# Three changes of order on VectorE, TensorE and ScalarE in a fused decoder layer: a weight split, two small products, and the exponentials of the SSD decays

## The chip, the cores and the metric

The kernel runs as one program on one core of a Trainium2 chip. The metric is the device time of one execution in microseconds. The engines run their own instruction streams in program order and meet through semaphores; in the profile they are called PE (TensorE), DVE (VectorE), ACT (ScalarE), POOL (GpSimd) and SP (SyncE, which issues nearly all transfers).

## What is computed

One decoder layer on 256 tokens of width 1024, all in float32. The parts that matter here, cut from the reference:

```
u    = RMSNorm(x);  proj = u @ w_in
z, xbc, dt_raw, q, k, v, qi, ki, wi, g_ssm, g_att = split(proj)
xbc  = silu(causal_dwconv(xbc));  xs, bm, cm = split(xbc)
dt   = softplus(dt_raw + dt_bias)                      # step sizes
a_cs = cumsum(dt * a)                                  # per chunk of 128 tokens, 32 heads
lmat = exp(where(causal, a_cs[t] - a_cs[s], -inf))     # decays
cb   = einsum('tgn,sgn->tsg', cm, bm)                  # B times C, 4 groups
y    = (cb * lmat) applied to x * dt  + d_skip * x
y_ssm = rms_norm(y * silu(z)) @ w_ssm_out
iscore = sum_h wi_h * relu(qi_h . ki)                  # indexer, 8 heads, keeps 64 keys per query
y_att = attention over the kept keys @ w_att_out
mix  = sigmoid(g_ssm) * y_ssm + sigmoid(g_att) * y_att;  x += mix @ w_mix_out
x += cross_attention(...);  x += mixture_of_experts(...);  out = rms_norm(x)
```

## The kernel before

Every weight matrix of the dense part comes in as "units" of 128 x 2048 floats (1 MB), in one fixed order: `kk`, `tm`, `qi0`, `qi1`, `bc0` to `bc3`, `xs0` to `xs7`, `q0` to `q3`, `z0` to `z7`, `g0` to `g7`, then the output projections. A unit is used in two parts: ScalarE copies it rounded to `hi_w` (line 596, `split_hi_through`), VectorE takes the rest into `lo_w` (line 915, `split_lo_through`), and TensorE makes three products for each block (lines 1480 to 1482). A unit holds two blocks ("steps") of 128 output columns, and a step is 24 products of 128 x 256. `hi_w` is a ring of three units, the raw weights one of five. `split_hi_through(n)` and `split_lo_through(n)` are written into the streams of ScalarE and VectorE by hand and do all units up to n that are not done yet; where one stands says when it runs.

Stage one, the indexer. After `kk` and `tm`, TensorE does the four `qi` steps, two from unit `qi0` and two from `qi1`, and after each of the last three a small product with the keys (`indexer`, line 1558). Before the change VectorE first computes the step sizes `dt` (lines 979 to 1012: some 20 short operations on tiny tiles, each waiting for the one before) and only then comes to the low parts of `qi1` and `bc0`, in the loop over four pairs of index heads.

Stage two, the convolution: 24 steps (8 `bc`, 16 `xs`), n = 0 to 23. For each, ScalarE does the last tap (line 701), VectorE three taps (lines 1072, 1073), ScalarE the SiLU (line 691). A step's PSUM bank is free again when VectorE has done its taps, four steps later the bank is used again. From n = 12 on VectorE also does a round of the top-64 search for each n. B times C is made for groups 0 and 1 after step `xs5` and for groups 2 and 3 after step `xs9` (line 1607, on banks 4 and 5); VectorE takes each group out of its bank with `cb_out`, three instructions, after n = 14, 15, 18 and 19. Groups 2 and 3 use the banks of 0 and 1, so TensorE waits for the `cb_out` before.

Stage three, the gates: 16 blocks b, each with 24 products for a gate step and one pair of SSD heads. In one block:
- TensorE broadcasts the cumulated sums of block b+1 (`cumsum_rows`, line 1685), does the gate step `g{b}`, applies the decayed matrix (line 1649, output `y`), and adds a sum of squares (line 1690).
- VectorE, in its loop over b: `exponents(b + 1)` (lines 1168 to 1170), on even b the low part of the unit two ahead (line 915), then `y_out(b - 1)` (line 1148) and `gated_lo(b - 4)`.
- ScalarE: `decays(b)` (line 772, two exponentials of 128 x 384), then `evac(g{b})`, which on even b first makes the high part of the unit two ahead (line 596) and then copies the gate step out of PSUM, then `square_y(b - 2)` and `gated_hi(b - 3)`.
- GpSimd: two products of decays with B times C (line 570), then `gate_y(b - 1)` (line 558), which waits for `y_out(b - 1)`. In order, so the two products of the next block stand behind it.

After that come the attention and SSM output projections, cross attention, and the mixture of experts, which streams the expert weights in 192 transfers of 1 MB.

Of the kernel before, what the change touches and what calls it, by code (L numbers as in the profile page):

```python
# [60 lines left out]
def hybrid_block(nc, x, mem, norm_mix, w_in, conv_w, conv_b, dt_bias, a_log, d_skip, ssm_norm,  # L61
# [3 lines left out]
    with ctx:  # L65
# [276 lines left out]
        UN = {u[0]: n for n, u in enumerate(units)}  # L342
# [235 lines left out]
        def _(act):  # L578
# [9 lines left out]
            def split_hi_through(n):  # L588

                while split[0] <= min(n, len(units) - 1):  # L590
                    m = split[0]
                    act.wait_ge(landed[m % RING], landed_value(m))
                    if m >= HI_RING:
                        wait_used(act, m - HI_RING)
                    w = unit_len(m)
                    nc.scalar.activation(hi_w[:, m % HI_RING, 0:w], raw_w[:, m % RING, 0:w], ACT.Copy)\  # L596
                        .then_inc(hi_done, 1)
                    split[0] += 1
# [48 lines left out]
            def evac(name, dst, scale=1.0, src=None):  # L647
                n = STEP[name]
                if name in FIRST_STEP:
                    split_hi_through(UN[FIRST_STEP[name]] + 2)  # L650
                act.wait_ge(proj_ready, n + 1)
                src = bank[bank_no[n]][:, 0:SEQ] if src is None else src
                nc.scalar.activation(dst, src, ACT.Copy, scale=scale).then_inc(evac_act, 1)
# [102 lines left out]
            def square_y(b):  # L756
                act.wait_ge(yg_ready, b + 1)
                if b >= 2:
                    act.wait_ge(ssq_mm, b - 1)
                nc.scalar.activation(ysq[:, b % 2, :], ysT[:, b, :], ACT.Square).then_inc(sq_ready, 1)  # L760

            def gated_hi(b):

                act.wait_ge(yg_ready, b + 1)
                nc.scalar.activation(y_hi[:, b, :], ysT[:, b, :], ACT.Copy, scale=sgain[:, b:b + 1])\
                    .then_inc(y_hi_done, 1)

            def decays(b):
                for h in (2 * b, 2 * b + 1):
                    act.wait_ge(seg_ready, h + 1)  # L770
                    sg = seg[:, h % 4, :]
                    nc.scalar.activation(sg, sg, ACT.Exp).then_inc(dec_ready, 1)
# [6 lines left out]
            wait_evac(act, "z15")  # L779
            nc.scalar.activation(zs[:, :, :], zs[:, :, :], ACT.Silu).then_inc(zsilu, 1)  # L780
            evac("g1", gates[:, 1, :])
            for b in range(2, 16):
                decays(b)
                evac(f"g{b}", gates[:, b, :])
                square_y(b - 2)
                if b >= 3:
                    gated_hi(b - 3)
# [42 lines left out]
            for h in range(X_HEADS):  # L830
                for i in range(NT):
                    n = NT * h + i
# [64 lines left out]
        def _(dve):  # L897
            chain = [0]

            def link(ins):  # L900
                chain[0] += 1
                ins.then_inc(dve_chain, 1)
                dve.wait_ge(dve_chain, chain[0])
# [4 lines left out]
            def split_lo_through(n):  # L908

                while split[0] <= min(n, len(units) - 1):  # L910
                    m = split[0]
                    split[0] += 1
                    w = unit_len(m)
                    dve.wait_ge(hi_done, m + 1)
                    tt(lo_w[:, m % RING, 0:w], raw_w[:, m % RING, 0:w], hi_w[:, m % HI_RING, 0:w].bitcast(F32),  # L915
                       ALU.subtract).then_inc(lo_done, 1)
# [58 lines left out]
            dve.wait_ge(prm_in, 16 * N_PRM)  # L975


            dve.wait_ge(prm_tr, 1)
            nc.vector.tensor_copy(prm[:, 0:136], bank[4][:, 0:136]).then_inc(prm_ready, 1)
            tt(wr[:, :, :], wr[:, :, :], bank[4][:, 136:144].unsqueeze(2).to_broadcast([P, KT, 36]), ALU.mult)\  # L980
# [54 lines left out]
            def topk_round(i):  # L1035
                lo, hi = ((0, 128), (128, 384))[i]
                m8 = st[:, 416 + 8 * i:424 + 8 * i]
                link(nc.vector.max(out=m8, in_=isc[:, lo:hi]))
                link(nc.vector.match_replace(out=isc[:, lo:hi], in_to_replace=m8, in_values=isc[:, lo:hi],
                                             imm_value=TAKEN))  # L1040

            def cb_out(g):

                dve.wait_ge(cb_ready, g + 1)
                ps = bank[4 + g % 2]
                tt(cbm[:, g, 0:128], ps[:, 0:128], tri[:, :], ALU.mult)
                nc.vector.tensor_copy(cbm[:, g, 128:256], ps[:, 128:256])
                tt(cbm[:, g, 256:384], ps[:, 256:384], tri[:, :], ALU.mult).then_inc(cb_done, 1)

            def decay_biases():  # L1050

                dve.wait_ge(acs_ready, 1)
                ts_(bias3[:, 0, :], bank[6][:, 0:32], -1.0, None, ALU.mult)
                ts_(bias3[:, 2, :], bank[6][:, 32:64], -1.0, None, ALU.mult)
                nc.vector.tensor_copy(bias3[:, 1, :], bank[6][:, 64:96]).then_inc(acs_done, 1)
                dve.wait_ge(acs_done, 1)
                tt(bias3[:, 1, :], bias3[:, 1, :], bias3[:, 0, :], ALU.add).then_inc(acs_done, 1)
                dve.wait_ge(acs_hi, 1)
                tt(acs_rows[32:64, :], bank[6][32:64, 128:384], acs_rows[32:64, :].bitcast(F32), ALU.subtract)\
                    .then_inc(acs_done, 1)  # L1060
# [3 lines left out]
            for n in range(24):  # L1064
                if n % 2 == 0:
                    split_lo_through(UN["bc0"] + n // 2 + 2)
                dve.wait_ge(conv_tap, n + 1)
                ps, cbuf = bank[bank_no[CONV_0 + n]], cacc[:, n % 4, :]
                ch = n + 16 if n < 8 else n - 8
                for k in (2, 1):  # L1070
                    late = CONV_K - 1 - k
                    link(stt(cbuf[:, late:SEQ], ps[:, 0:SEQ - late], cw[:, k, ch:ch + 1], cbuf[:, late:SEQ], ALU.mult, ALU.add))  # L1072
                stt(cbuf[:, 3:SEQ], ps[:, 0:SEQ - 3], cw[:, 0, ch:ch + 1], cbuf[:, 3:SEQ], ALU.mult, ALU.add)\
                    .then_inc(conv_done, 1)
                if n >= 12:
                    topk_round(n % 2)
                if n == 15:
                    decay_biases()
                if n in (14, 15, 18, 19):
                    cb_out((14, 15, 18, 19).index(n))  # L1080
            for j in range(4):
                split_lo_through(UN["q0"] + j + 2)
                if j < 2:
# [130 lines left out]
            for b in range(8):  # L1214
                n = STEP[f"so{b}"]
# [60 lines left out]
            for h in range(X_HEADS):  # L1276
                for i in range(NT):
                    n = NT * h + i
# [3 lines left out]
                for i in range(NT):  # L1282
                    n = NT * h + i
# [163 lines left out]
            with dve.Fori(0, n_more) as j:  # L1447
                select(j + PAIRS // 2 - 1)
                gathered_out(j + PAIRS // 2 - 1, (4, 5, 4, 5))
                for o in range(2):  # L1450
                    n = 2 * j + PAIRS - 2 + o
# [17 lines left out]
        def _(pe):  # L1469
# [3 lines left out]
            def use_unit(name):  # L1473

                wait_low(pe, UN[name])
                return parts(name)
# [33 lines left out]
            def fm_step(name, w, c0, act_parts, nk=KT):  # L1510

                b = bank_of(name)
                for k in range(nk):
                    last = product(b[:, 0:SEQ], [x[:, k, c0:c0 + P] for x in w], [x[:, k, :] for x in act_parts],
                                   k == 0, k == nk - 1)
                last.then_inc(proj_ready, 1)
# [69 lines left out]
            for b in range(16):  # L1586
                if b % 2 == 0:
                    w = use_unit(f"xs{b // 2}")
                fm_step(f"xs{b}", w, P * (b % 2), u_parts)
                if b == 3:  # L1590

                    pe.wait_ge(dt_ready, 2)
                    mm(bank[6][:, 0:32], tri[:, :], dA[:, 0, :], start=True, stop=True)
                    mm(bank[6][:, 32:64], tri[:, :], dA[:, 1, :], start=True, stop=True)
                    mm(bank[6][:, 64:96], ones[:, :], dA[:, 0, :], start=True, stop=True)
                    for i in range(NT):
                        left = dA_four[:, i, :, :].rearrange("p a h -> p (a h)")
                        last = mm(bank[6][:, P + P * i:2 * P + P * i], left, tri[:, :], start=True, stop=True)
                    last.then_inc(acs_ready, 1)
                if b in (5, 9):  # L1600

                    pe.wait_ge(conv_silu, 8)
                    pe.wait_ge(idx_relu, 4)
                    for g in ((0, 1) if b == 5 else (2, 3)):
                        if g >= 2:
                            pe.wait_ge(cb_done, g - 1)
                        mm(bank[4 + g % 2][:, 0:256], bc[:, g, 0:P], bc[:, 4 + g, :], start=True, stop=True)
                        mm(bank[4 + g % 2][:, 256:384], bc[:, g, P:SEQ], bc[:, 4 + g, P:SEQ], start=True,
                           stop=True).then_inc(cb_ready, 1)
# [389 lines left out]
```

## Time and profile before

| what | us |
|---|---|
| median of 3 runs | 1003.4 (1003.19 to 1004.51) |
| time of the profiled execution | 1004.63 |
| span in that execution, first to last instruction | 1002.9 |
| TensorE busy in the span | 916.0 (91%) |
| VectorE busy | 448.9 (45%) |
| ScalarE busy | 308.4 (31%) |
| GpSimd busy | 107.2 (11%) |
| mean granted TensorE clock | 0.993 of full |

The profiled execution took 1.23 us more than the median. Times in the trace count from the first instruction. An entry such as "[4.24 <-DVE lo_w L915]" says that the engine stood idle for 4.24 us before this instruction, and that what ended the wait was VectorE's instruction of line 915 that writes `lo_w`.

### The profile page before, as it was taken

The numbers are of one execution on the slowest core, as the hardware profiler recorded it, in microseconds if no ns is written. First come the engines' busy times: TensorE is split into PE (matmuls) and PEld (weight loads), VectorE is DVE, ScalarE is ACT, GpSimd is POOL, SyncE is SP. The second block draws the span as 40 slices with busy tenths as digits, with TensorE's granted clock in tenths as the row PEclk, the third lists the DMA queues.
The fourth block names the chain that finished last, engine by engine and source line by source line (L and its number), as shares of the span: only waits on it lengthen the run. The fifth ranks groups of instructions, "written<-read, shape, count | busy, mean of one in ns | idle before, by whom it ended". The sixth has DMA issues, their size and how long they took to land.

```text
span 1002.9 us, 13810 instructions
## 1 busy us (share of the span) xinstructions
PE 916.0 (91%) x5693; PEld 634.6 (63%) x5693; DVE 448.9 (45%) x826; ACT 308.4 (31%) x503; POOL 107.2 (11%) x115
## 2 busy tenths in 40 slices
PE   3899889998999999989898999999999898898886
PEld 3799888898889999879675343434343343433432
DVE  5478997676786765365536121212121121211212
ACT  4355445667558443344323000000000000000002
POOL 1000006964662000000000000000000000000000
PEclk9899999999999999999999999999999999999999
DMA  9445354344326667755258999999999999999994
GB/s 217 151 129 179 121 160 143 111 127 127 126 86 178 200 180 283 252 168 210 84 210 323 420 421 421 422 421 421 421 422 421 422 421 422 421 421 421 421 417 172
DMA packets 111896, 278.01 MB, mean 277 GB/s; under 512 B 14866, under 2 KB 78402, under 8 KB 87770
## 3 DMA queue, kind: packets, MB, share of 16 engines
q1 hardware_dynamic: 111690, 276.61, 73.2%
q8 instruction: 45, 0.74, 0.3%
q10 hardware_dynamic: 144, 0.52, 0.1%
q14 instruction: 17, 0.14, 0.0%
HBM read 276.06 MB, written 1.05 MB: 276 GB/s over the span
## 4 chain that ended last, share of the span: by engine, by line
PE 58%; DMA 12%; DVE 11%; SPq 6%; issue 5%; POOL 3%; ACT 3%; DVEq 0%; POOLq 0%; ACTq 0%
PE bank L1876 14%; PE bank L1480 9%; PE bank L1481 9%; PE bank L1482 9%; DMA moe<-in_w_e_up_dram 8%; PE bank L1907 7%; SPq L385 6%; DVE lo_w L915 3%; DMA moe<-in_w_e_gate_dram 3%; POOL work L570 2%; PE bank L1843 2%; PE bank L1893 2%; ACT hi_w L596 1%; DMA moe<-in_w_e_down_dram 1%; DVE work L1072 1%
## 5 line engine op out<-in xcount | busy, mean ns | idle before, releaser
L1876 PE MATMUL bank<-moe,xg 128*64 128x512 f32 x1024 | 228.5, 595 | 19.1 <-DMA moe<-in_w_e_up_dram 9.0
L1480 PE MATMUL bank<-u_hi,hi_w 128*128 128x256 f32 x632 | 184.8, 292 | 11.3 <-DVE lo_w L915 10.4
L1482 PE MATMUL bank<-u_hi,lo_w 128*128 128x256 f32 x632 | 181.1, 286 | 0.0
L915 DVE TENSOR_TENSOR lo_w<-raw_w,hi_w 128x2048 fp32r<-128x2048 f32 x68 | 155.4, 2290 | 56.1 <-ACT hi_w L596 55.8
L1876 PEld LDWEIGHTS bank<-moe,xg 128*64 128x64 f32 x1024 | 74.7, 137 | 156.0 <-issue 153.4
L1481 PE MATMUL bank<-u_lo,hi_w 128*128 128x256 f32 x568 | 163.2, 287 | 0.0
L596 ACT ACTIVATE hi_w<-raw_w 128x2048 fp32r<-128x2048 f32 x68 | 128.5, 1892 | 31.1 <-PE bank L1482 29.2
L1480 PEld LDWEIGHTS bank<-u_hi,hi_w 128*128 128x128 f32 x632 | 123.7, 196 | 15.1 <-issue 10.1
L1482 PEld LDWEIGHTS bank<-u_hi,lo_w 128*128 128x128 f32 x632 | 123.7, 196 | 0.0
L1907 PE MATMUL bank<-moe,moe_buf 128*64 128x512 f32 x480 | 107.0, 596 | 6.1 <-DVE xg L1406 4.7
L1481 PEld LDWEIGHTS bank<-u_lo,hi_w 128*128 128x128 f32 x568 | 111.5, 196 | 0.0
L873 ACT ACTIVATE y_pair_hi<-bank 128x512 fp32r<-128x512 f32 x32 | 19.1, 597 | 300.0 <-PE bank L1907 280.7
L1907 PEld LDWEIGHTS bank<-moe,moe_buf 128*64 128x64 f32 x480 | 33.9, 137 | 70.3 <-issue 64.3
L1437 DVE TENSOR_TENSOR y_pair_lo<-bank,y_pair_hi 128x512 fp32r<-128x512 f32 x32 | 22.1, 692 | 117.9 <-ACT y_pair_hi L873 117.9
L1426 DVE SCALAR_TENSOR_TENSOR moe_buf<-moe_buf,bank 128x512 f32<-128x512 f32 x16 | 12.0, 748 | 109.0 <-PE bank L1876 109.0
L1414 DVE CAST ST<-bank 128x256 fp32r<-128x256 f32 x16 | 6.8, 425 | 110.2 <-PE bank L1885 110.2
L867 ACT ACTIVATE moe_buf<-bank 128x512 f32<-128x512 f32 x16 | 9.6, 597 | 125.7 <-PE bank L1876 125.7
L1480 PE MATMUL bank<-a_hi,hi_w 128*128 128x256 f32 x128 | 36.9, 288 | 0.0
L1480 PE MATMUL bank<-y_hi,hi_w 128*128 128x256 f32 x128 | 36.3, 284 | 0.0
L1481 PE MATMUL bank<-y_lo,hi_w 128*128 128x256 f32 x128 | 36.2, 283 | 0.0
L1482 PE MATMUL bank<-y_hi,lo_w 128*128 128x256 f32 x128 | 36.2, 283 | 0.0
L1481 PE MATMUL bank<-a_lo,hi_w 128*128 128x256 f32 x128 | 36.2, 283 | 0.0
(310 smaller groups left out, 1373.4 us busy)
## 6 DMA issues: line engine op xcount, KB each, us to landing
moe<-in_w_e_gate_dram SPq DMA_DIRECT2D x64, 1024.0 KB, 26.2
moe<-in_w_e_up_dram SPq DMA_DIRECT2D x64, 1024.0 KB, 26.1
moe<-in_w_e_down_dram SPq DMA_DIRECT2D x64, 1024.0 KB, 26.4
raw_w<-in_w_in_dram SPq DMA_DIRECT2D x34, 1024.0 KB, 5.6
raw_w<-in_w_ssm_out_dram SPq DMA_DIRECT2D x8, 1024.0 KB, 5.8
raw_w<-in_w_xkv_dram SPq DMA_DIRECT2D x8, 1024.0 KB, 5.9
raw_w<-in_w_att_out_dram SPq DMA_DIRECT2D x4, 1024.0 KB, 5.0
raw_w<-in_w_mix_out_dram SPq DMA_DIRECT2D x4, 1024.0 KB, 5.2
```

Of the source, the lines that this page charges most:

```text
L385: sp.dma_start(moe_slot[s][a][:, :].rearrange("p (t n) -> p t n", t=t if by_columns else t // 2), src)\
L570: nc.gpsimd.tensor_tensor(mdec[:, 2 * ((b + 1) % 2) + a, :], seg[:, 2 * (b % 2) + a, :], cbm[:, h // 8, :], ALU.mult).then_inc(m_ready, 1)
L596: nc.scalar.activation(hi_w[:, m % HI_RING, 0:w], raw_w[:, m % RING, 0:w], ACT.Copy)\
L915: tt(lo_w[:, m % RING, 0:w], raw_w[:, m % RING, 0:w], hi_w[:, m % HI_RING, 0:w].bitcast(F32), ALU.subtract).then_inc(lo_done, 1)
L1437: tt(y_pair_lo[:, c, :], bank[2 + c][:, :], y_pair_hi[:, c, :].bitcast(F32), ALU.subtract).then_inc(m_ylo, 1)
L1480: mm(dst, left[0], right[0], start=first, stop=False)
L1481: mm(dst, left[0], right[1], start=False, stop=False)
L1482: return mm(dst, left[1], right[0], start=False, stop=last)
L1843: last = mm(bank[b0 + q % 2][:, 256 * (k % 2):256 * (k % 2) + 256], part[:, i, k, :], S[:, i, :, :], start=(i == 0 and part is xn_hi), sto ...
L1876: last = mm(ps[64 * a:64 * a + 64, :], xg[:, k, P * o + CAP * a:P * o + CAP * a + CAP], w[:, k % (KT // 2), :], start=(k == 0), stop=(k == ...
L1893: last = mm(acc_bank[i][c][:, :], ST[o][:, i, :], y[:, c, :], start=False, stop=False, skip_group_check=True)
L1907: last = mm(bank[2 + c][64 * a:64 * a + 64, :], hT[:, k, CAP * a:CAP * a + CAP], w[:, k % 2, 512 * c:512 * c + 512], start=(k == 0), stop= ...
```

## The change

Three edits:
- VectorE does `split_lo_through(UN["qi1"])`, the low part of unit `qi1`, ahead of the parameter copies and the step sizes.
- B times C of groups 2 and 3 is made after step `xs13` in place of `xs9`, and taken out after n = 21 and 22 in place of 18 and 19.
- On ScalarE `decays` runs one block ahead in the gate stage: `decays(2)` ahead of the loop, and in block b `decays(b + 1)` ahead of `evac(g{b})`, where `decays(b)` stood.

```
             evac("g1", gates[:, 1, :])
+            decays(2)
             for b in range(2, 16):
-                decays(b)
+                if b + 1 < 16:
+                    decays(b + 1)
                 evac(f"g{b}", gates[:, b, :])
                 square_y(b - 2)
                 if b >= 3:
...
             dve.wait_ge(prm_in, 16 * N_PRM)
+            split_lo_through(UN["qi1"])
             dve.wait_ge(prm_tr, 1)
             nc.vector.tensor_copy(prm[:, 0:136], bank[4][:, 0:136]).then_inc(prm_ready, 1)
...
-                if n in (14, 15, 18, 19):
-                    cb_out((14, 15, 18, 19).index(n))
+                if n in (14, 15, 21, 22):
+                    cb_out((14, 15, 21, 22).index(n))
...
-                if b in (5, 9):
+                if b in (5, 13):
                     pe.wait_ge(conv_silu, 8)
                     pe.wait_ge(idx_relu, 4)
```

## Rows read from the trace of the kernel before

**Rows 1.** The page: the chain that ended last by engine, and DMA share in 40 slices.
```profile
DMA  9445354344326667755258999999999999999994
...
PE 58%; DMA 12%; DVE 11%; SPq 6%; issue 5%; POOL 3%; ACT 3%; DVEq 0%; POOLq 0%; ACTq 0%
```

**Rows 2.** Waits of PE, 0 to 420 us: total, times, longest.
```profile
PE bank L1649 <- POOL work L570: 5.4, 6, 1.5
PE bank L1607 <- DVE cbm L1048: 3.5, 2, 3.1
```

**Rows 3.** Timeline of PE around the third indexer step: start, duration, instruction, idle before.
```profile
39.69 0.60 PE L1558 MATMUL bank<-ki,qiT 64*128 64x256 f32 x4
44.52 0.58 PE L1480 MATMUL bank<-u_hi,hi_w 128*128 128x256 f32 x1 [4.24 <-DVE lo_w L915]
...
50.70 0.39 PE L1480 MATMUL bank<-u_hi,hi_w 128*128 128x256 f32 x1
...
54.63 0.38 PE L1480 MATMUL bank<-u_hi,hi_w 128*128 128x256 f32 x1
```

**Rows 4.** Windows: length, busy PE, PEld, DVE, ACT, POOL; clock, DMA, GB/s.
```profile
44.50:47.00 2.50, 2.48 (x11) 2.48 (x12) 2.46 (x3) 0.00 (x0) 0.00 (x0) 0.50 0.00 0
...
100.00:125.00 25.00, 21.49 (x162) 20.89 (x161) 23.99 (x55) 10.82 (x17) 0.00 (x0) 0.93 0.40 122
125.00:150.00 25.00, 21.81 (x180) 21.29 (x180) 24.09 (x52) 12.43 (x17) 0.00 (x0) 1.00 0.52 164
```

**Rows 5.** Timeline of ACT: the high part of unit `qi1`.
```profile
28.80 1.90 ACT L596 ACTIVATE hi_w<-raw_w 128x2048 fp32r<-128x2048 f32 x1
```

**Rows 6.** Timeline of DVE: parameters, step sizes, two low parts, last index heads.
```profile
32.56 0.30 DVE L979 COPY prm<-bank 128x136 f32<-128x136 f32 x1 [9.16 <-PE bank L1551]
...
35.78 0.42 DVE L986 COPY small_tm<-bank 128x256 f32<-128x256 f32 x1 [2.35 <-PE bank L1576]
...
42.18 4.49 DVE L915 TENSOR_TENSOR lo_w<-raw_w,hi_w 128x2048 fp32r<-128x2048 f32 x2
...
59.57 0.87 DVE L1028 SCALAR_TENSOR_TENSOR isc<-work,small_tm,isc 128x128 f32<-128x128 f32 x2 [1.80 <-ACT work L677]
```

**Rows 7.** Timeline of PE where the convolution stage ends.
```profile
147.42 0.63 PE L1622 MATMUL bank<-ident,ysT 128*128 128x128 f32 x4 [0.83 <-DVE xdt L1093]
```

**Rows 8.** Timeline of PE in the gate stage (L1685 broadcasts, L1649 is `y`).
```profile
254.43 0.59 PE L1685 MATMUL bank<-acs_rows,head_sel 128*128 128x256 f32 x2
...
263.50 0.58 PE L1685 MATMUL bank<-acs_rows,head_sel 128*128 128x256 f32 x2
...
271.88 0.66 PE L1649 MATMUL bank<-work,xdt 128*64 128x256 f32 x4 [0.38 <-POOL work L570]
...
273.03 0.58 PE L1685 MATMUL bank<-acs_rows,head_sel 128*128 128x256 f32 x2
...
309.25 0.66 PE L1649 MATMUL bank<-work,xdt 128*64 128x256 f32 x4 [0.74 <-POOL work L570]
```

**Rows 9.** Timeline of DVE in block 6 of the gate stage.
```profile
264.12 0.35 DVE L1168 TENSOR_SCALAR work<-bank,pos_all 128x128 f32<-128x128 f32 x1 [1.60 <-PE bank L1685]
...
265.42 0.35 DVE L1170 TENSOR_SCALAR work<-bank,pos_all 128x128 f32<-128x128 f32 x1
...
266.20 2.29 DVE L915 TENSOR_TENSOR lo_w<-raw_w,hi_w 128x2048 fp32r<-128x2048 f32 x1 [0.43 <-ACT hi_w L596]
...
268.41 0.47 DVE L1148 SCALAR_TENSOR_TENSOR ysT<-ysT,prm,bank 128x256 f32<-128x256 f32 x1
```

**Rows 10.** Timeline of ACT in block 6.
```profile
263.44 0.93 ACT L772 ACTIVATE work<-work 128x384 f32<-128x384 f32 x2
264.27 1.90 ACT L596 ACTIVATE hi_w<-raw_w 128x2048 fp32r<-128x2048 f32 x1
```

**Rows 11.** Timeline of POOL in block 6: `gate_y(5)`.
```profile
268.96 0.92 POOL L558 TENSOR_TENSOR ysT<-ysT,zs 128x256 f32<-128x256 f32 x1 [2.94 <-DVE ysT L1148]
```

**Rows 12.** Timeline of PE at a wait in a later stage.
```profile
435.86 0.50 PE L1480 MATMUL bank<-hi_w,u_hi 128*128 128x512 f32 x1 [2.36 <-DVE xres L1235]
```

More of the change, by code:

```diff
@@ L781, in _ @@
             evac("g1", gates[:, 1, :])
+            decays(2)
             for b in range(2, 16):
-                decays(b)
+                if b + 1 < 16:
+                    decays(b + 1)
                 evac(f"g{b}", gates[:, b, :])
@@ L975, in _ @@
             dve.wait_ge(prm_in, 16 * N_PRM)
+            split_lo_through(UN["qi1"])
             dve.wait_ge(prm_tr, 1)
@@ L1078, in _ @@
                     decay_biases()
-                if n in (14, 15, 18, 19):
-                    cb_out((14, 15, 18, 19).index(n))
+                if n in (14, 15, 21, 22):
+                    cb_out((14, 15, 21, 22).index(n))
             for j in range(4):
@@ L1599, in _ @@
                     last.then_inc(acs_ready, 1)
-                if b in (5, 9):
+                if b in (5, 13):
                     pe.wait_ge(conv_silu, 8)
```

## The prediction, written before the changed kernel ran

> **What bounds the kernel now.** I read the page first, then the waits of TensorE, then timelines of single stages. The chain that ended last is TensorE for 58% of the span, VectorE for 11%, GpSimd for 3%, and transfers with their issue for 18% [rows 1]. The reader is to see two halves there: from slice 22 of 40 on (about 530 us) the 16 DMA engines are full, and that is the stream of expert weights; ahead of it they never are for long [rows 1]. All three edits lie ahead of 320 us. The expert loads start behind steps of the projections that follow the gate stage, so a shift of the gate stage's end moves the start of that stream, and the end of the kernel, by the same amount. I count every microsecond at the end of the gate stage fully.
>
> The waits of TensorE then say where time ahead of 320 us is not TensorE's own. Three places belong to this change: a wait for a low part in the indexer [rows 3], a wait for `cb_out` [rows 2], and six waits for GpSimd's products in the gate stage, 5.4 us in all [rows 2]. Each looks like a gain of its size for one edit. Whether it is must be read from what else is late at that place, so I take them one by one.
>
> **The low part of `qi1` ahead of the step sizes.** TensorE ends the first indexer product at 40.29 (39.69 + 0.60) and starts the third `qi` step at 44.52; the idle time before it is put down to VectorE's `lo_w` [rows 3]. VectorE does that low part at 42.18, right behind the step sizes, as one of two that together take 4.49 [rows 6]. Its input, the high part, is there at 30.70 (28.80 + 1.90) [rows 5]. In the new order VectorE starts it at about 30.8 and, at half of 4.49 (2.2 us), ends near 33.0. The parameter copy that began at 32.56 slips by 0.5; it had waited 9.16 us for TensorE [rows 6]. Behind it stands the copy of 35.78, which had 2.35 us of idle time before it [rows 6], so the step sizes start when they did. The move costs VectorE nothing here.
>
> TensorE can then go on at 40.29: 4.23 us are won. More comes with them. After the stop the granted clock is 0.50, the 1.2 GHz level, in the window from 44.50 [rows 4]; the third `qi` step and its indexer product take 6.18 us (44.52 to 50.70), the fourth with the same work 3.93 (50.70 to 54.63) [rows 3]. Without the stop the third should take 3.93 too, another 2.25. Together 6.48 us.
>
> Does the rest follow? VectorE's last index heads at 59.57 waited 1.80 us for ScalarE, which waited for TensorE's last indexer product [rows 6], so this string moves with TensorE. What VectorE must do up to there fits: `bc0`'s low part ends near 44.4 (42.18 + 2.25), and it then has two more pairs of heads and one low part (under 2 us and 2.2 us each) before the last pair, which now may start at 53.1 (59.57 - 6.48): 44.4 + 1.7 + 1.9 + 2.2 + 1.9 = 52.1. One microsecond to spare. The convolution loop behind it starts 6.5 us sooner. Value taken: -6.5. Bounds: -6.5, and -4.2 if the clock is low at that step for another reason; a loss would need the step sizes to become late, and they have 1.9 us of room (2.35 - 0.5).
>
> **B times C four blocks on.** This takes away waits of 3.5 us [rows 2], and part of a low clock after them (0.93 in the mean of that window [rows 4]). But in the windows from 100 to 150 us VectorE is busy 23.99 and 24.09 of 25 us, while TensorE is busy 21.49 and 21.81 [rows 4]: VectorE sets the pace, with its taps, its top-64 rounds and its low parts. The stage ends where TensorE waits for VectorE's first `xdt`, at 147.42 [rows 7]. The two `cb_out` only change place within that stretch, so VectorE's sum of work up to 147 is the same, and TensorE, freed of one wait, waits longer for a PSUM bank instead. Value taken: 0. Bounds: -5 (3.5 of wait and some 1.7 for the clock, (1 - 0.93) x 25) if TensorE were the bound, and +0.6 if VectorE must wait for the later products by one `cb_out`'s worth; I exclude more, since TensorE is done with step 21 before VectorE can tap it.
>
> **The exponentials one block ahead.** The point is what stands behind them in ScalarE's stream. Take block 6, an even one. TensorE begins the broadcast for block 7 at 263.50; VectorE forms the exponents of block 7 from 264.12, released by that broadcast after 1.60 us of idle time, and ends the second head's at 265.77 (265.42 + 0.35) [rows 8, 9]. In the old order ScalarE does at 263.44 the exponentials of block 6, whose exponents had been ready, and at 264.27, 0.83 later, the high part of the next unit [rows 10]. VectorE's low part waits for just that (0.43 idle, released by line 596) and runs at 266.20; behind it in VectorE's stream stands `y_out(5)` at 268.41 [rows 9]; behind that, on GpSimd, `gate_y(5)` at 268.96, for which GpSimd had idled 2.94 us [rows 11]; behind that GpSimd's two products of block 7; and `y` of block 7 on TensorE at 271.88, which waits for them by 0.38 [rows 8]. So high part, low part, `y_out`, `gate_y`, products, `y` is one string with no slack, already a little late.
>
> In the new order block 6 has the exponentials of block 7 ahead of the high part. They can't start before VectorE has the exponents: the second at about 265.8, and it holds ScalarE for 0.42 (half of 0.83) [rows 9, 10]. The high part starts near 266.2 in place of 264.27: 1.95 later, and the whole string with it. `y(7)` comes at 273.83, and the next pair's broadcast, 1.15 behind `y` (273.03 - 271.88 [rows 8]), at 274.98. From broadcast to broadcast that is 11.48 for two blocks, where it was 9.53 with its wait. TensorE's own work does not cover it: two blocks of work are 9.53 - 0.38 = 9.15, so it now waits 2.3 in every second block.
>
> This happens on each even b from 4 to 14, six times. From the broadcast of 254.43 to `y` of block 15 at 309.25 were 54.82 [rows 8]. Now: five turns of 11.48 and a last stretch from broadcast to `y` of 10.33 (271.88 - 263.50 + 1.95), 67.73. That is +12.9. At b = 2 the exponents of block 3 are long ready, and the two extra exponentials only put the high part back by their own 0.83 [rows 10], on the same string: +0.8. Sum for this edit: +13.7. The lower bound is a gain: the six waits for GpSimd, 5.4, without the longest, 1.5 [rows 2], which stands behind the large SiLU that is not moved, so 3.9, if the high part were not on the path. The upper bound is the clock, below.
>
> **The sum.** Against the profiled execution: 1004.63 - 6.5 + 0 + 13.7 = 1011.8. The median of the runs is 1.2 below that execution, so 1010.6 is what I expect of the median.
>
> **The clock, a rule against the trace.** A wait of 2.36 us at 435.86 left the products behind it at their pace, 0.50 for the first of 128x512 [rows 12]; the stop of 4.24 brought the 1.2 GHz level [rows 3, 4], and so I count no clock loss for waits of 2.3. The Trainium skill, "TensorE: Matmul & The Clock Gate", section "HAM oscillation — how this bites in real kernels", warns that a loop which makes TensorE wait in every turn may lose the high clock in every turn. By the one the time is 1010.6; by the other the rival below applies.
>
> **The rivals.**
> - *The exponentials ahead pay off.* If the exponents of the next block were ready when ScalarE comes to them, the waits for GpSimd would shrink: -6.5 and up to -3.9, from 993 to 997 (1003.4 less these); I put it at 995. It decides at the point where the broadcast for block b+1 is done before block b-1's gate step ends. Against it: VectorE idles 1.60 for that broadcast [rows 9], and the order of TensorE is not changed. For it: the 5.4 us of waits are real [rows 2].
> - *The clock falls in the new waits.* At half speed what lies between `y` and the next broadcast, 1.15, doubles; the rest of the loss falls into the next wait. Six times 1.15: +6.9, 1017.5. Against it, the row of 435.86; for it, that the waits come every 11.5 us.
> - *VectorE swallows the indexer's gain.* If VectorE can't follow in the indexer, having 1 us to spare by my sum, up to 6.5 stay unpaid: 1014 to 1017.
> - *B times C pays after all*, if a TensorE freed earlier lets ScalarE's taps come sooner and VectorE has hidden waits between short instructions: up to -5, 1005.5. Against it, VectorE's 48 of 50 us.
>
> **How the numbers follow.** Chances: forecast 0.67, with its own range from 1008 to 1013; exponentials pay off 0.12; clock 0.08; swallowed 0.06; B times C pays 0.07. The range from 1005 to 1018 takes in the last three and leaves out the first rival and a little at the edges of the others. A change of 0.2%, 2 us, is about what a measurement of this kernel can tell from none: 1001.4 to 1005.4. Faster comes from the first rival, 0.12; same from a mixture at the edge of it and of the fourth, 0.05; slower the rest, 0.83.
>
> **What the profile after would show.** Right: no idle time on TensorE before the third `qi` step and a clock of 1.00 through it; VectorE as full as before up to the first `xdt`, with that point some 6.5 sooner; in the gate stage ScalarE idle in front of line 772 on even blocks, released by VectorE's line 1170, line 596 right behind it, and TensorE waiting 2 to 2.5 us for GpSimd's line 570 in every second block, broadcast to broadcast 11.5. Wrong: waits for GpSimd that shrink; a string where the low part is not what `y_out` stands behind; a convolution stage that ends sooner by more than 6.5, or a clock of 0.50 in the gate stage.

## The result, and the profile after

The changed kernel takes 1017.2 us in the median (1016.3 to 1017.75) beside 1003.4 for the kernel before (1003.2 to 1004.5): 1.0131 times, 95% interval 1.0119 to 1.0143. It is slower, as forecast, and within the range, but 6.6 us above the forecast of 1010.6 and above the forecast's own range of 1008 to 1013. The profiled execution is 1016.65 us with a span of 1014.9, against 1004.63 and 1002.9: +12.0.

The page of the changed kernel, the chain that ended last by engine and the DMA share in 40 slices:

```profile
DMA  9555434443224667756357899999999999999994
...
PE 63%; DVE 10%; DMA 10%; issue 7%; POOL 3%; ACT 3%; SPq 3%; DVEq 0%; POOLq 0%; ACTq 0%
```

The expert stream still fills the DMA engines, and it still starts behind the rest [rows 1]. So I cut the span at four points of TensorE: the first broadcast of the gate stage, the last `y` (309.25 before [rows 8], 317.74 after, shown below), the transposes of the memory path's result (line 1497 on `xdt`) and the first expert product. The other three in TensorE's timeline, before and then after:

```profile
232.26 0.72 PE L1685 MATMUL bank<-acs_rows,head_sel 128*128 128x256 f32 x4
327.96 1.13 PE L1494 MATMUL bank<-ident,xdt 128*128 128x128 f32 x8 [1.54 <-issue]
545.86 4.51 PE L1876 MATMUL bank<-moe,xg 128*64 128x512 f32 x20 [1.99 <-DVE xg L1406]
```

```profile
225.23 0.72 PE L1688 MATMUL bank<-acs_rows,head_sel 128*128 128x256 f32 x4
338.04 1.13 PE L1497 MATMUL bank<-ident,xdt 128*128 128x128 f32 x8 [1.54 <-issue]
556.30 4.49 PE L1879 MATMUL bank<-moe,xg 128*64 128x512 f32 x12 [1.99 <-DVE xg L1409]
```

The stage up to the broadcast became 7.0 shorter. Of that, 0.45 lies ahead of the first indexer product, which starts anywhere from 37.9 to 39.4 us in the profiled executions of this document. The gate stage became 15.5 longer (76.99 to 92.51), the tail behind it, up to the transposes, 1.6 longer (18.71 to 20.30), the projections behind that 0.4 longer, the expert stage 1.6 longer (457.0 to 458.6). All up to the transposes is called the front below.

**The indexer.** TensorE's timeline after, at the place of [rows 3]:

```profile
38.91 0.93 PE L1561 MATMUL bank<-ki,qiT 64*128 64x128 f32 x8 [0.75 <-ACT qiT L653]
39.76 0.39 PE L1483 MATMUL bank<-u_hi,hi_w 128*128 128x256 f32 x1
...
43.67 0.39 PE L1483 MATMUL bank<-u_hi,hi_w 128*128 128x256 f32 x1
```

The stop of 4.24 us is gone: the third `qi` step stands right behind the first indexer product and takes 3.91 with its product (39.76 to 43.67), where it took 6.18. VectorE's timeline, at the place of [rows 6]:

```profile
30.35 2.29 DVE L917 TENSOR_TENSOR lo_w<-raw_w,hi_w 128x2048 fp32r<-128x2048 f32 x1 [6.92 <-ACT hi_w L596]
...
35.32 0.42 DVE L989 COPY small_tm<-bank 128x256 f32<-128x256 f32 x1 [2.02 <-PE bank L1579]
```

The low part runs in time in which VectorE had nothing, and the step sizes still find 2.02 of idle time before them, after 2.35.

**The convolution stage.** Windows after, with the columns of [rows 4] (the first is the third `qi` step), and TensorE where the stage ends [rows 7]:

```profile
39.70:43.70 4.00, 4.00 (x35) 3.48 (x33) 3.73 (x10) 3.06 (x4) 0.00 (x0) 1.00 0.81 258
...
100.00:125.00 25.00, 21.99 (x179) 21.51 (x177) 23.95 (x57) 10.71 (x16) 0.00 (x0) 1.00 0.51 160
125.00:150.00 25.00, 21.03 (x162) 20.71 (x163) 23.83 (x48) 11.06 (x15) 4.06 (x3) 0.93 0.41 127
```

```profile
140.38 0.63 PE L1625 MATMUL bank<-ident,ysT 128*128 128x128 f32 x4 [1.42 <-DVE xdt L1096]
```

Through the third `qi` step the clock is 1.00, where it was 0.50. VectorE is as full as before, and TensorE's wait for the first `xdt` stands 7.04 earlier.

**The gate stage.** TensorE's waits up to 420 us [rows 2], then its timeline:

```profile
PE bank L1652 <- POOL work L570: 17.7, 9, 2.7
...
PE bank L1483 <- DVE work L1076: 5.0, 2, 2.6
PE bank L1625 <- DVE xdt L1096: 1.4, 1, 1.4
```

```profile
258.49 0.66 PE L1652 MATMUL bank<-work,xdt 128*64 128x256 f32 x4 [2.29 <-POOL work L570]
...
259.65 0.59 PE L1688 MATMUL bank<-acs_rows,head_sel 128*128 128x256 f32 x2
...
269.94 0.66 PE L1652 MATMUL bank<-work,xdt 128*64 128x256 f32 x4 [2.29 <-POOL work L570]
...
271.62 0.99 PE L1688 MATMUL bank<-acs_rows,head_sel 128*128 128x256 f32 x2
...
282.33 0.66 PE L1652 MATMUL bank<-work,xdt 128*64 128x256 f32 x4 [1.70 <-POOL work L570]
...
317.74 0.68 PE L1652 MATMUL bank<-work,xdt 128*64 128x256 f32 x4 [2.71 <-POOL work L570]
```

The wait for `cb_out` has become two waits for the bank that VectorE's taps empty (line 1076). The waits for GpSimd are 17.7 where they were 5.4. One of 1.7 to 2.7 stands ahead of `y` in each second block. From broadcast (259.65) to `y` (269.94) are 10.29 us; the working of the prediction has 10.33.

The string behind it, in ScalarE's, VectorE's and GpSimd's timelines of block 6 [rows 9 to 11]:

```profile
261.17 0.53 ACT L772 ACTIVATE work<-work 128x384 f32<-128x384 f32 x1 [2.14 <-DVE work L1173]
261.95 0.52 ACT L772 ACTIVATE work<-work 128x384 f32<-128x384 f32 x1 [0.25 <-DVE work L1173]
262.38 1.89 ACT L596 ACTIVATE hi_w<-raw_w 128x2048 fp32r<-128x2048 f32 x1
```

```profile
264.30 2.29 DVE L917 TENSOR_TENSOR lo_w<-raw_w,hi_w 128x2048 fp32r<-128x2048 f32 x1 [2.39 <-ACT hi_w L596]
266.51 0.47 DVE L1151 SCALAR_TENSOR_TENSOR ysT<-ysT,prm,bank 128x256 f32<-128x256 f32 x1
```

```profile
267.07 0.90 POOL L558 TENSOR_TENSOR ysT<-ysT,zs 128x256 f32<-128x256 f32 x1 [5.82 <-DVE ysT L1151]
267.93 1.95 POOL L570 TENSOR_TENSOR work<-work,cbm 128x384 f32<-128x384 f32 x2
```

Read it from top to bottom: ScalarE idles 2.14 for the exponents and does the exponentials, then at once the high part; VectorE idles 2.39 for the high part; `y_out(5)` stands behind the low part; GpSimd idles 5.82 for `y_out`; its products end at 269.9, where `y` starts. Each idle row names the engine above it.

### The profile page after: what moved, and what is told of

Same layout as the page of the kernel before. It is cut to its first block, busy times and chain, and to the rows that moved or that the text cites. A ratio compares the mean times of both kernels' runs of the same rounds, so it can differ in the third digit from the quotient of the medians.

```text
span 1014.9 us, 13810 instructions
## 1 busy us (share of the span) xinstructions
PE 922.1 (91%) x5693; PEld 638.2 (63%) x5693; DVE 449.1 (44%) x826; ACT 309.6 (31%) x503; POOL 108.5 (11%) x115
## 4 chain that ended last, share of the span: by engine, by line
PE 63%; DVE 10%; DMA 10%; issue 7%; POOL 3%; ACT 3%; SPq 3%; DVEq 0%; POOLq 0%; ACTq 0%
PE bank L1879 16%; PE bank L1483 9%; PE bank L1484 9%; PE bank L1485 9%; PE bank L1910 8%; DMA moe<-in_w_e_up_dram 8%; DVE lo_w L917 3%; PE bank L1846 3%; SPq L385 2%; POOL work L570 2%; PE bank L1896 2%; ACT hi_w L596 2%; DMA moe<-in_w_e_down_dram 1%; DVE work L1075 1%; PE bank L1561 1%
## 5 line engine op out<-in xcount | busy, mean ns | idle before, releaser
L1485 PE MATMUL bank<-a_hi,lo_w 128*128 128x256 f32 x128 | 36.4, 284 | 0.0
```

The lines of the kernel that those rows point to most:

```text
L1485: return mm(dst, left[1], right[0], start=False, stop=last)
```

## Experiments

Each kernel was timed in five rounds, against the kernel before on the same chip. My theory: the low part is worth about 6.6, B times C nothing, and the exponentials ahead cost all of the rest by the late high part. Rivals: that the parts are not additive, that the cost is the clock's, and that it lies with something other than the high part.

### One part alone, and two without the exponentials

e1 has the low part alone, e2 B times C alone, e3 the exponentials alone, e4 the low part and B times C. Each is the kernel before with these hunks of the change:

```diff
+            split_lo_through(UN["qi1"])                    # e1, e4
...
-                if n in (14, 15, 18, 19):                      # e2, e4
+                if n in (14, 15, 21, 22):
...
-                if b in (5, 9):                                # e2, e4
+                if b in (5, 13):
...
-                decays(b)                                      # e3, with decays(2) ahead
+                if b + 1 < 16:
+                    decays(b + 1)
```

> Only the low part of qi1 goes ahead of the step sizes. Theory: the stop of 4.2 us ahead of the third qi step goes, and with it the 1.2 GHz level behind it, 6.5 us in all, and the whole string behind moves with it: 997 us, ratio 0.9935; TensorE's wait for the first xdt stands near 141 us of the span. Rival (VectorE swallows it): the stop goes but VectorE's stage ends less than 4 us sooner, 1000 us or more.

> Only B times C of groups 2 and 3 goes four blocks on. Theory: VectorE sets the pace of that stage, TensorE's wait only moves to a PSUM bank, first xdt at 146.8 to 147.4 us, time within 0.6 us of before. Rival (it pays): up to 5 us, 998.5. The changed kernel's stage ended 7.03 us sooner where 6.48 were reckoned for the low part, so 0.55 may be this edit's: then first xdt at 146.9 and 1002.9 us.

> Only the exponentials run a block ahead. Theory as predicted, without any clock: +13.7, 1017 us, two blocks in 11.48 us and TensorE waiting 2.3 in every second block. Theory with the clock as the changed kernel's trace has it: 0.5 more in some turns and 1.6 behind the last block, so +17 to +21, 1020 to 1024 us, with the granted clock below 0.95 in windows of the gate stage.

> The changed kernel without the exponentials ahead: the low part and B times C alone. Theory: the sum of the two runs before, 996.4 us (-7.0), gate stage as in the kernel before with two blocks in 9.1 to 9.5 us and no low clock in it. If the cost of the exponentials is additive, the changed kernel less this one is the same as the exponentials alone less the kernel before.

| kernel | median us | ratio to before, 95% | first broadcast | gate stage | tail |
|---|---|---|---|---|---|
| before | 1004.27 | | 232.26 | 76.99 | 18.71 |
| e1 | 999.01 | 0.9947 [0.9934, 0.9961] | 224.69 | 77.00 | 18.72 |
| e2 | 1004.27 | 1.0008 [0.9998, 1.0018] | 231.91 | 77.03 | 18.70 |
| e3 | 1023.3 | 1.0194 [1.0176, 1.0212] | 230.19 | 92.51 | 20.31 |
| e4 | 998.22 | 0.9947 [0.9933, 0.9960] | 224.22 | 77.02 | 18.70 |

The last three columns are read from TensorE's timeline in each trace. The low part touches the first of these columns alone, the exponentials the last two alone. Counted from the first indexer product, which lies at 38.37 in e1 and 39.36 before, the stretch to the first broadcast is 186.32 in e1 and 192.90 before: -6.58. B times C is nothing in the time; in e2's trace the `cb_out` wait has become the same two bank waits, 5.0 us in all, as in the changed kernel. The exponentials cost 17.1 us by the stages (92.51 - 76.99 and 20.31 - 18.71), and 19.0 in the medians (1023.3 - 1004.27); its trace has another 2.0 behind the front, of which more below. The parts add up: in the medians the changed kernel is 19.0 above e4 (1017.2 - 998.2), as e3 is above the kernel before. e4 itself is 1.8 above the 996.4 that was expected; in its trace the projections took 219.3, 1.4 longer than before.

### Is it the high part's place?

e5 keeps the exponentials ahead, but puts the high part ahead of them. e6 leaves ScalarE as changed and puts `y_out` ahead of the low part on VectorE, so that `gate_y` does not stand behind a late high part. e8 has e6's order on VectorE and the exponentials in the old place.

```diff
             for b in range(2, 16):
+                if b % 2 == 0:                                 # e5, ScalarE
+                    split_hi_through(UN[f"g{b // 2}"] + 2)
                 if b + 1 < 16:
                     decays(b + 1)
...
-                if b % 2 == 0:                                 # e6 and e8, VectorE
-                    split_lo_through(UN[f"g{b // 2}"] + 2)
                 if b >= 1:
                     y_out(b - 1)
+                if b % 2 == 0:
+                    split_lo_through(UN[f"g{b // 2}"] + 2)
```

> The changed kernel with the high part of the unit (even blocks) moved ahead of the exponentials of the next block; the exponentials stay a block ahead. Theory (the string high part, low part, y_out, gate_y, products): the high part no longer waits for the exponents, two blocks take 9.1 us, the waits of TensorE for GpSimd in blocks 5 to 15 go; as the kernel without the exponentials ahead or up to 1.5 better, 996.7 to 998.2 us. Rival (exponentials ahead are dear by holding up the copy of the gate step and what stands behind it on ScalarE): the turn stays above 11 us, 1014 or more.

> The changed kernel with VectorE's low part behind y_out in even blocks; ScalarE's order as in the changed kernel, so the high part is still late. Theory: y_out and gate_y no longer stand behind the late high part, the turn falls to 9.1 us, 995.3 to 998 us, although line 596 still starts behind the exponentials. Rival (the late high part or the held-up copies themselves cost): the turn stays above 11 us, 1014 or more.

> Low part of qi1 and B times C as changed, the exponentials in their old place, VectorE's low part behind y_out in even blocks. Theory: the waits for GpSimd that the kernel before had come from the same string; they fall from 5.4 to about 2.5 (those behind the large SiLU), 995.3 us, and the exponentials ahead add nothing to it. Rival: without the exponentials ahead the waits stay, 998 us.

e5: 997.99 us, 0.9935 [0.9919, 0.9952], gate stage 75.59. e6: 1001.19, 0.9966 [0.9955, 0.9977], gate stage 78.12; at most 998 was expected. e8: 997.77, 0.9931 [0.9917, 0.9945], gate stage 74.58. With the high part first the whole cost is gone, the early exponentials notwithstanding. With the high part late and `y_out` freed of it most of the cost is gone too. So the cost is neither in the exponentials nor in ScalarE's time, but in the string from high part to `y`.

e6's gate stage stays 3.5 above e8's. Its GpSimd and VectorE timelines show where GpSimd's products take longer:

```profile
261.28 3.07 POOL L570 TENSOR_TENSOR work<-work,cbm 128x384 f32<-128x384 f32 x1
...
270.15 4.03 POOL L570 TENSOR_TENSOR work<-work,cbm 128x384 f32<-128x384 f32 x2
```

```profile
270.91 2.39 DVE L917 TENSOR_TENSOR lo_w<-raw_w,hi_w 128x2048 fp32r<-128x2048 f32 x1 [2.00 <-ACT hi_w L596]
```

Two products take 1.95 in the changed kernel; here the second of a pair takes 3.07, and a pair 4.03, while VectorE does a low part beside them. The move takes the low part off the string and lays it beside the products. In e8 the high part is earlier, and the low part falls beside a `gate_y` (2.86 us) behind which TensorE does not wait. That these products are all of the 3.5 was not tested.

Do the early exponentials bring anything in an order that lets them? TensorE's waits for GpSimd up to 420 us, in e5 and then in e8:

```profile
PE bank L1654 <- POOL work L570: 4.2, 4, 1.5
```

```profile
PE bank L1650 <- POOL work L570: 3.2, 4, 1.5
```

In both, TensorE waits for GpSimd in none of blocks 4 to 14, where two blocks take 9.08, so nothing is left to win there; in block 15 it waits 0.26 in e5 and 0.20 in e8. e8, with the exponentials in the old place, has the shorter gate stage, 74.58 against 75.59, but nearly all of that 1.0 is in block 3, where the early `y_out` cuts a wait from 1.45 to 0.50 (0.50 in e6, too). So neither run shows the exponentials themselves to pay. e5's gate stage is 1.4 shorter than e4's (75.59, 77.02), but there the high part is earlier too, and no run separates the two. e8's time lies at its rival's 998 and not at the theory's 995.3, though the waits fell from 5.4 to 3.2: in its profiled execution the projections took 1.6 longer than before, of which more below. By the medians e4, e5 and e8 can't be told apart; e8 is the lowest, and below both kernels: 0.69% under before and, by the two ratios, about 2% under the changed one.

### The clock, and the tail

Of the 15.5 us in the gate stage the string's working gave 13.7. Windows of the changed kernel around two waits of equal length, and over the whole gate stage:

```profile
258.40:260.50 2.10, 2.01 (x16) 1.66 (x17) 0.55 (x2) 0.63 (x2) 2.10 (x4) 1.00 1.08 371
269.90:272.00 2.10, 2.06 (x11) 1.42 (x12) 0.27 (x1) 0.57 (x2) 2.10 (x3) 0.63 1.02 352
272.00:274.00 2.00, 2.00 (x11) 2.00 (x10) 1.35 (x6) 0.45 (x1) 0.66 (x1) 0.53 0.02 6
...
225.00:318.00 93.00, 75.18 (x575) 66.28 (x575) 58.09 (x134) 52.87 (x89) 45.31 (x47) 0.96 0.29 91
```

Behind the wait at 258.49 the granted clock is 1.00; behind the one at 269.94, also 2.29 long, it is 0.63 and then 0.53. From there `y` to broadcast is 1.68 (269.94 to 271.62), where it was 1.16 after the wait at full clock (258.49 to 259.65). The slow broadcast, 0.99 in place of 0.59, puts back what waits for it as well: from broadcast to `y` are 10.71 (271.62 to 282.33), where they were 10.29. So this turn, from `y` to `y`, is 12.39 beside 11.45, though the wait in it is down to 1.70. In this execution the clock fell so behind two waits of the stage (269.94 and 293.77), not behind those of 2.26 at 247.05 and of 2.29 at 258.49, and once more behind the last `y`. e7 fills the waits with products into a bank that nothing reads, so that TensorE works while it waits:

```diff
+                if b >= 3 and b % 2 == 1:
+                    for _ in range(12):
+                        mm(bank[3][:, 0:SEQ], u_hi[:, 0, 0:P], u_hi[:, 0, :], start=True, stop=True)
                 pe.wait_ge(m_ready, 2 * b + 2)
```

> The changed kernel with twelve more products of 128x128 by 128x256 on TensorE, into a PSUM bank that nothing reads, ahead of the wait in odd blocks from 3 on: 1.44 us of work in waits of 2.3. Theory (what the prediction missed is the clock): all turns take 11.4 us, clock 1.00 through the gate stage and behind it, 3.4 us less than the changed kernel, 1013.8 us. Rival (the longer turns have another cause): as the changed kernel or longer.

e7: 1014.61, 1.0096 [1.0080, 1.0112]. Its window over the gate stage:

```profile
225.00:318.00 93.00, 83.73 (x672) 75.06 (x670) 58.93 (x136) 53.34 (x89) 46.10 (x48) 1.00 0.29 91
```

The clock is 1.00, and the gate stage 90.95: the string alone is 13.96 (90.95 - 76.99), the clock 1.56 (92.51 - 90.95). The split is good to some 0.2, since e7's turns are 11.48 to 11.49 and the changed kernel's at full clock 11.45. The tail stayed long, 20.10, so at most 0.2 of its 1.6 is the clock. The kernel is 2.6 below the changed one, where 3.4 was expected. VectorE and GpSimd in the tail of the changed kernel, then GpSimd there in the kernel before:

```profile
318.88 0.48 DVE L1151 SCALAR_TENSOR_TENSOR ysT<-ysT,prm,bank 128x256 f32<-128x256 f32 x1 [3.01 <-PE bank L1653]
319.28 2.29 DVE L917 TENSOR_TENSOR lo_w<-raw_w,hi_w 128x2048 fp32r<-128x2048 f32 x1
```

```profile
319.44 2.71 POOL L558 TENSOR_TENSOR ysT<-ysT,zs 128x256 f32<-128x256 f32 x1 [1.07 <-DVE ysT L1151]
```

```profile
310.75 0.74 POOL L558 TENSOR_TENSOR ysT<-ysT,zs 128x256 f32<-128x256 f32 x1 [0.86 <-DVE ysT L1148]
```

The last `gate_y` took 0.74 and takes 2.71. Before, VectorE's next low part came only at 311.46, when it was done. Now `y(15)` is late by its own wait, but the high part that feeds that low part is not (it follows the last gate projection, which stands ahead of the wait, and starts at 316.35), and so the low part starts with `gate_y(15)`. e9 and e10 put two short steps of `gated_lo` between them; e9 on e7, e10 on the changed kernel, and e11 is the changed kernel again beside them.

```diff
             y_out(15)
+            for b in range(12, 14):
+                gated_lo(b)
             split_lo_through(UN["ao0"] + 2)
-            for b in range(12, 16):
+            for b in range(14, 16):
                 gated_lo(b)
```

> The changed kernel with the twelve more products in the waits of odd blocks, and with VectorE's low part of unit ao2, which stood right behind the last y_out, moved behind two gated_lo. Theory: behind the last y the loss is not the clock but VectorE's low part beside GpSimd's last gate_y (2.7 us where the kernel before has 0.74); with both cures the stretch from the last y to the first transposes of memory falls from 20.1 to about 18.7 us, as before, and the kernel to 3 us under the changed one. Rival (the clock or the wait itself): the stretch stays at 20.1.

> The changed kernel with the low part of unit ao2 moved alone, no products added. Theory: gate_y of the last block takes 0.7 to 1.2 us in place of 2.71; the stretch from the last y to the transposes falls from 20.3 towards 19, by what the low clock there leaves; the gate stage stays at 92.5 us. About 1 us under the changed kernel.

> The changed kernel once more, on the same chip as the two runs beside it, so that 1 to 3 us can be told: 1016 to 1018 us, gate stage 92.5 us, 20.3 us from the last y to the transposes.

e9: 1013.26, 1.0086 [1.0072, 1.0100]. e10: 1012.29, 1.0088 [1.0074, 1.0102]. e11: 1016.55, 1.0127 [1.0105, 1.0149].

e11 is also a second look at the clock's price. Its gate stage is 91.32, not the 92.5 that was expected, although it is the same kernel and its clock fell behind two waits of the stage, too. TensorE in e11:

```profile
258.29 0.66 PE L1652 MATMUL bank<-work,xdt 128*64 128x256 f32 x4 [2.31 <-POOL work L570]
...
259.45 0.70 PE L1688 MATMUL bank<-acs_rows,head_sel 128*128 128x256 f32 x2
...
269.88 0.66 PE L1652 MATMUL bank<-work,xdt 128*64 128x256 f32 x4 [0.95 <-POOL work L570]
```

Here the fall came later behind `y`: the broadcast starts 1.16 behind it, as at full clock, and the turn is 11.59, with most of the slow stretch taken out of the next wait. So the clock's price in this gate stage was 1.56 in one execution of the changed kernel and 0.37 in another (91.32 - 90.95).

GpSimd's last `gate_y` in e10 and then in e11:

```profile
318.46 0.91 POOL L558 TENSOR_TENSOR ysT<-ysT,zs 128x256 f32<-128x256 f32 x1 [0.85 <-DVE ysT L1151]
```

```profile
317.83 2.71 POOL L558 TENSOR_TENSOR ysT<-ysT,zs 128x256 f32<-128x256 f32 x1 [0.86 <-DVE ysT L1151]
```

The step is back at 0.91, and the tail at 18.71 in both e9 and e10: the lengthening of the tail was this collision, 1.4 us with the clock at 1.00 (20.10 in e7, 18.71 in e9) and 1.5 to 1.6 without e7's products. But e10's median lies 4.3 below e11's, more than the collision and than the 1 us that was expected, and e9, whose filled waits make its gate stage 1.6 shorter than e10's (90.96, 92.58), is 1.0 above e10. Most of that stands behind the front. The group of the first expert products (duration min/median/max in ns, first and last start) in e11, then in e10:

```profile
L1879 PE MATMUL bank<-moe,xg x1024: 592/592/1061, 556.2 to 993.2; 128*64 128x512 f32 x171
```

```profile
L1881 PE MATMUL bank<-moe,xg x1024: 592/592/644, 553.5 to 988.6; 128*64 128x512 f32 x171
```

From there to the end of the span are 458.9 us in e11 and 457.0 in e10. Over the thirteen profiled executions this stretch is 456.9 to 457.1 in seven, and 458.6 to 458.9 in six; the six are those whose granted clock from 540 to 560 us is 0.83 to 0.94 (before, after, e1 to e11: 1.00, 0.84, 0.94, 1.00, 0.91, 1.00, 0.91, 1.00, 1.00, 1.00, 0.83, 1.00, 0.83). The projections ahead of it vary too, from 217.8 to 219.7 between the transposes and the first expert product. So up to 3.7 us behind the front come and go. Faster kernels are among the six (e1, e5), so a later front is not what brings it.

The projections go with the clock as well. Windows of e11 and then of e10:

```profile
425.00:450.00 25.00, 21.80 (x89) 17.30 (x88) 13.09 (x15) 10.47 (x14) 0.00 (x0) 0.93 0.56 189
```

```profile
425.00:450.00 25.00, 21.79 (x95) 17.38 (x94) 13.45 (x15) 10.67 (x16) 0.00 (x0) 1.00 0.52 175
```

In this window the mean clock is 0.93 in six executions (e4 to e8 and e11), and their projections take 219.3 to 219.7; it is 1.00 in the other seven, and theirs take 217.8 to 218.3. So both lengthenings go with a stretch at the lower clock. What brings that stretch in one execution and not in another was not found.

## Why the prediction was right in sign and too low

**The low part of `qi1`: right.** Forecast -6.5, stage -6.58. Stop, clock and the room on VectorE are as worked out. In the medians 5.3 arrived in e1 (1004.27 - 999.01; 997 was expected of it), whose profiled execution has the longer expert stretch.

**B times C: right.** Forecast 0; e2's interval, 0.9998 to 1.0018, has 1.0 in it, and the wait moved to a bank, as said.

**The exponentials ahead: the mechanism right, the sum too small.** The string was forecast at +13.7, from turns of 11.48; e7, with the clock held, has turns of 11.48 to 11.49 and 13.96 in all. e5 and e6 show that the cause is the late high part and what stands behind it. That early exponentials cost nothing by themselves is shown by e5; that they bring nothing is shown only so far that e5 and e8 leave no wait in blocks 4 to 14 that they could shorten.

**The step that failed: "I count no clock loss for waits of 2.3".** It was drawn from one row [rows 12]: a wait of 2.36 with no loss behind it. The trace after has waits of 2.29 with no loss (258.49) and with loss (269.94), so the length of one wait does not decide, and one row could not bear the zero. A clock of 0.50 in the gate stage was one of the prediction's own signs of being wrong. Measured: 1.56, and 0.37 in e11, not the rival's 6.9. The rival's price for one fall, 1.15, was near (0.94 in the turn shown); but the clock fell in two turns, not six. That the median, 1017.2, stands beside this rival's 1017.5 is chance: most of the difference from the forecast has other sources, below. The Trainium skill, "TensorE: Matmul & The Clock Gate", section "HAM oscillation — how this bites in real kernels", warns that a loop that waits in every turn can lose the high clock in every turn; the trace agrees in part: the clock fell in some turns, and is 0.96 in the mean of the stage.

**The term that was missing: the tail.** The prediction carried the late end of the gate stage on one for one. It did not ask what runs beside the last `gate_y` once `y(15)` is late and the high part is not: +1.59, of which e9 and e10 show 1.4 to 1.6 to be the collision with VectorE's low part. The Trainium skill, "SBUF — State Buffer", section "Who interferes with whom", says that a VectorE instruction with two inputs in SBUF and a GpSimd instruction that reads SBUF lock each other out, the second waiting for the first; here the low part started first, at 319.28, and `gate_y`, started at 319.44, ended 0.58 behind it (322.15, 321.57), having taken 2.71 in place of 0.74, which agrees.

**The rest.** In the profiled execution: forecast +7.2, measured +12.0. The 4.8 between them are clock 1.56, tail 1.59, expert stage 1.59, the projections 0.36, the string 0.26, less 0.08 in the low part and the 0.45 ahead of the first indexer product. The expert stage's 1.59 goes with the change of clock told above, and whether this order makes it likelier stays open; so does why the medians (+13.8) lie another 1.8 above the profiled difference.

The rivals are settled: the exponentials don't pay in this order, VectorE does not swallow the indexer's gain, B times C does not pay, and the clock falls behind some of the new waits, at less than a quarter of its price.

## What to carry to other kernels

When a short step is put ahead of a long one in an engine's stream, ask what waits for the long one: here two exponentials, ready late, held back a high part that three other engines stood behind, and the same two exponentials behind that high part cost nothing. When a string is put back, look at its end, too: something that is not on it keeps its time and may now run beside a step that it used to follow. And a row that shows no clock loss behind one wait is no price for the same wait in every turn; keep both ends in the sum, and price the clock from more than one execution.

## What was not expected of the hardware

GpSimd's steps grow by nearly the length of a VectorE low part (2.29) beside them: 0.74 to 2.71 for 128x256, and 3.07 for one product of 128x384 where two took 1.95. Two waits of the same 2.29 us in one loop left the granted clock at 1.00 and at 0.53 to 0.63. And the expert stage, in most of which the DMA engines are full, ends 1.6 us later where its first products ran at the lower clock: twenty of them stand in the first 4.5 us before, twelve after (the rows at 545.86 and 556.30). The first twelve in the changed kernel, grouped as above:

```profile
L1879 PE MATMUL bank<-moe,xg x12: 643/1030/1061, 556.3 to 559.8; 128*64 128x512 f32 x12
```

Their median is 1.03 us; over the whole group it is 0.59.
